# Even ring slots of the weight stream issued by SyncE, odd ones by GpSimd

**Trace summary.** One profiled execution on the slowest core, in us unless ns is written; L12 is line 12 of the kernel. 1 busy time (PEld: TensorE's weight loads), 2 busy tenths in 40 slices (PEclk: granted clock), 3 DMA queues, 4 the chain that ended last, 5 costly groups with the idle time before them and its releaser, 6 DMA issues.

```text
span 606.4 us, 6666 instructions; the slowest of 8 cores (603.4 to 606.4 us)
## 1 busy us (share of the span) xinstructions
PE 421.7 (70%) x2834; PEld 159.8 (26%) x2834; DVE 186.8 (31%) x375; ACT 62.1 (10%) x132; POOL 169.8 (28%) x203
## 2 busy tenths in 40 slices
PE   0499999997767965665566566595456557389774
PEld 0333367675412442001002002021311000053211
DVE  2610000000012220000002001948899999820002
ACT  0202010000113301200001001370210000020000
POOL 4021111211211121111111211320476879507200
PEclk9997989999968995557555756687657885569778
DMA  8999999999999999999999999999999999999991
GB/s 242 336 320 347 331 327 347 341 342 344 327 336 350 346 337 339 327 343 345 343 343 344 325 344 344 344 345 340 315 340 345 345 340 313 350 338 339 337 324 68
DMA packets 29645, 199.45 MB, mean 329 GB/s; under 512 B 4989, under 2 KB 5261, under 8 KB 5393
## 3 DMA queue, kind: packets, MB, share of 16 engines
q0 software_dynamic: 27648, 193.18, 93.8%
q1 hardware_dynamic: 864, 5.51, 2.9%
q10 hardware_dynamic: 1104, 0.35, 0.3%
HBM read 206.92 MB, written 0.26 MB: 342 GB/s over the span
## 4 chain that ended last, share of the span: by engine, by line
DMA 54%; PE 25%; issue 11%; DVE 8%; ACTq 1%; ACT 1%; DVEq 0%; POOLq 0%
DMA ring<-in_peer_v,second_table_rows 8%; DMA ring<-in_battn 8%; DMA ring<-in_gate 7%; DMA ring<-in_v 7%; DMA ring<-in_pleg 7%; DMA ring<-in_wout 7%; DMA ring<-in_wq 6%; PE ps L564 6%; PE ps L645 6%; DVE x_rows L1426 4%; DMA ln_in_cols<-in_ln_in 4%; PE ps L618 3%; PE ps L621 2%; PE ps L578 1%; PE ps L919 1%
## 5 line engine op out<-in xcount | busy, mean ns | idle before, releaser
L564 PE MATMUL ps<-ring,x_t 128*32 128x512 f32 x480 | 79.2, 761 | 40.5 <-DVE bias L1380 29.4
L1426 DVE SCALAR_TENSOR_TENSOR x_rows<-ring,x_rows 128x2048 f32<-128x2048 f32 x32 | 73.2, 2287 | 0.6
L564 PE MATMUL ps<-ring,probs 128*32 128x512 f32 x256 | 47.5, 835 | 30.9 <-DMA ring<-in_wq 16.0
L645 PE MATMUL ps<-x_t,ring 128*128 128x256 f32 x256 | 57.3, 382 | 5.4 <-DMA ring<-in_k 5.3
L547 POOL DMA_INDIRECT ring<-in_peer_v,second_table_rows x32 | 50.4, 1574 | 29.8 <-PE ps L564 16.0
L645 PEld LDWEIGHTS ps<-x_t,ring 128*128 128x128 f32 x256 | 48.0, 190 | 17.7 <-DMA ring<-in_k 8.1
L537 POOL DMA_INDIRECT ring<-in_peer_u,first_table_rows x24 | 41.0, 1706 | 39.3 <-DVE first_table_rows L1356 24.5
L564 PE MATMUL ps<-ring,own_t 128*32 128x512 f32 x256 | 39.6, 719 | 7.4 <-DMA ring<-in_gate 7.4
L564 PE MATMUL ps<-ring,k_t 128*32 128x512 f32 x128 | 26.3, 922 | 17.9 <-DMA ring<-in_wout 17.9
L564 PEld LDWEIGHTS ps<-ring,x_t 128*32 128x32 f32 x480 | 12.4, 122 | 82.8 <-DVE bias L1380 57.6
L504 POOL DMA_DIRECT2D ring<-in_gate x32 | 16.9, 528 | 59.3 <-PE ps L645 25.3
(11 more groups left out here) (286 smaller groups left out, 450.9 us busy)
## 6 DMA issues: line engine op xcount, KB each, us to landing
ring<-in_gate POOLq DMA_DIRECT2D x32, 1024.0 KB, 39.7
ring<-in_wout POOLq DMA_DIRECT2D x16, 1024.0 KB, 44.8
ring<-in_wq POOLq DMA_DIRECT2D x16, 1024.0 KB, 44.3
ring<-in_pleg POOLq DMA_DIRECT2D x16, 1024.0 KB, 43.6
ring<-in_poolq POOLq DMA_DIRECT2D x13, 1024.0 KB, 39.6
ring<-in_k POOLq DMA_DIRECT2D x8, 1024.0 KB, 34.0
ring<-in_bpool POOLq DMA_DIRECT2D x8, 1024.0 KB, 33.6
ring<-in_v POOLq DMA_DIRECT2D x8, 1024.0 KB, 43.7
```

What stands on the lines that cost most here:

```text
L564: r = mm(PS[n * T:(n + 1) * T, bank, :], stationary, RING[:, s, n * QW:(n + 1) * QW], start=start, stop=stop, skip_group_check=True)
L645: r = mm(PS[:, K_BANKS + h // 2, (h % 2) * S:(h % 2 + 1) * S], RING[:, slot_of(unit), c:c + VD], XT[:, k, :], start=(k == 0 and h % 2 == 0 ...
L1426: v.scalar_tensor_tensor(out=PRODUCT, in0=RING[:, slot_of(unit), :], scalar=1.0, in1=XREP, op0=ALU.mult, op1=ALU.mult, accum_out=H[:, j:j ...
```

**Starting point.**

| | us |
|---|---|
| time, median of 3 runs | 610.17 (609.23 to 611.26) |
| profiled execution: span of its slowest core | 606.4 |
| TensorE (PE) busy | 421.7 |
| VectorE (DVE) busy | 186.8 |
| GpSimd (POOL) busy | 169.8 |
| L504, GpSimd idle before dense issues until TensorE was done (by lines L564, L645, L621) | 174.3 + 59.3 + 34.4 |
| chain of waits: last pleg tile, from its issue at 378.86 to its landing | 42.36 |

**Task.**

```python
x = layer_norm(x, ln_in_g, ln_in_b)
h = x @ w_in                      # pool | q | k | v | gates
yp = causal_pool_mixer(h_pool, pool_grp_w, pool_scale)
ya = rms_norm(diff_attention(q1, q2, k1, k2, v, lam, bias), subln_g)
merged = g0 * (yp @ w_branch_pool) + g1 * (ya @ w_branch_attn)
x = layer_norm(ALPHA * x + merged @ w_out, ln1_g, ln1_b)
# PEER: 8 heads, 16 of 128 * 128 single-neuron experts for each token and head
q = x @ peer_wq
ids, gates = product_key_topk(q, keys1, keys2)
f = (gelu(x . peer_u[ids]) * gates) @ peer_v[ids]
e = sigmoid(x @ ple_gate_w) * (p @ ple_w)
x = layer_norm(ALPHA * x + f + e, ln2_g, ln2_b)
```

**Modification.**

`by_sync(n)` picks the tiles of slots 0, 2, ..., 14. SyncE issues these on its own queue, in stream order, after the same wait for the slot; GpSimd issues the rest and, as before, all gathers. The tiles, their slots, their order of use and the waits of their users stay as they were.

```diff
+        def by_sync(n):
+            return n < FIRST_TILES or n % SLOTS % 2 == 0
 
         @block.sync
         def _(sp):
...
             for n in range(FIRST_TILES):
                 sp.dma_start(RING[:, n, :], a["poolq"][n]).then_inc(first_in[n], 16)
+            for n in range(FIRST_TILES, DENSE):
+                if by_sync(n):
+                    wait_slot(sp, n)
+                    sp.dma_start(RING[:, n % SLOTS, :], source(*STREAM[n])).then_inc(raw_in[n % SLOTS], 16)
             sp.wait_ge(out_ready, 1)
...
             for n in range(FIRST_TILES, SLOTS):
-                load(n)
+                if not by_sync(n):
+                    load(n)
...
-                load(n)
+                if not by_sync(n):
+                    load(n)
```

More of the change, by code:

```diff
@@ L480, in wait_unit, with source @@
                     eng.wait_ge(first_in[s], 16)
+        def source(name, m):
+            if name in ("poolq", "k", "v", "gate"):
+                return a[name][m]
+            return a[name][m * P:(m + 1) * P, :]
+        def by_sync(n):
+            return n < FIRST_TILES or n % SLOTS % 2 == 0
         @block.sync
@@ L495, in _ @@
         def _(pool):
[L496 to L499, removed]
             def load(n):
```

**Estimate beforehand.** The prediction took DMA transfers to bound the kernel almost everywhere the change acts, the time being bytes over rate plus start and tail. It summed 610.2 + 0 (rate) + 0 (order) = 610 us, range 605.5 to 616.

**After the run.** Run time went up by 1.9%.

The changed kernel takes 622.42 us (621.44 to 622.72) beside 610.71 us for the kernel before on the same chip: ratio 1.0187, 95% interval 1.0171 to 1.0204, slower by 11.7 us. The profiled execution has a span of 620.9 us, 14.5 us more than the 606.4 of before.

A forecast was written before the change was run, and what follows sets the result against it.

The forecast's parts named there:

- Rate: term 0: Dense stages and whole run: SyncE's and GpSimd's queues cost equally per MB, so splitting tiles between them adds 0 us.
- Order: term 0: Dense stream: neighbouring tiles land in pairs, but some 40 us of queued work keeps both queues fed; 0 us.
- The strongest way to slower: Hand-over: SyncE under-served, pleg's last tiles up to 24 us later, about 10 us empty transfer, 620 us; slower overall 0.28.
- About 13 us are to spare: Hand-over from pleg: first eight gathers hold about 24 us of transfer; ninth waited until 10.5 us after pleg's last landing.

**Why the prediction was wrong.**

The main cause of the 11.7 us: from wout to pleg, the last stages of the dense stream, the dense tiles came from two queues, and the gathers stood in only one of them. TensorE, which takes the tiles in stream order, was therefore late with the results on which the gathers hang: the ids of the experts, for which the first gather waits, came at 399.0 us instead of 385.2, and the row numbers that DVE works out for the ninth gather at 448.4 instead of 430.8. The DMA engines ran dry, for 8.5 us near 445 us and 4.4 us near 562. With GpSimd alone issuing the dense tiles from wout on, and the two queues left in place before that, the kernel took 616.15 us beside 616.11 for the kernel before.

- That DMA transfers bound the kernel, and that GpSimd's issue time was off the path, was right for the dense stages. The change cut GpSimd's dense issues from 128 to 60, and the kernel became slower. Behind the ninth gather it is only half of the truth: before the change DVE was busy for 39.69 of the 40 us from 460 to 500 us, beside full DMA engines.
- "Rate: term 0" was right. The dense stages ran at 337 to 340 GB/s with two queues, at 338 to 342 with all dense tiles on SyncE, and at 338 to 343 before.
- "Order: term 0" is the step that failed. The prediction took it that neighbouring tiles would land in pairs and that this costs nothing while 40 us of work stand queued. They did not land in pairs: SyncE's took 44.6 us from issue to landing and GpSimd's 18.7. The early ones lay in their slots, and TensorE took up the last tile of wout 14.4 us late, at 333.7 us, before any gather was issued. The gap goes with the number of slots, as equal halves would have it: with SyncE on the 8 even slots its tiles of wout took 48.1 us and GpSimd's 21.2; with the slots swapped GpSimd, now with 8, took 46.5 and SyncE 33.2, and the last tile of wout was 6.9 us late. (At the start SyncE's queue also holds x and three more tiles; what that adds was not tried by itself.) Queued bytes keep the engines busy; they don't put TensorE where it was in the stream. In the dense stages that is free. It is paid at the first result that something else waits for.
- The strongest way to slower had the right place and nearly the right size (620 us for 622.4 measured), with half of its mechanism. It wanted SyncE's queue to be served less than its share. It got exactly its share, 8.54 MB against 8.45 from 380 to 430 us, and that was enough, as the gathers are up to eight tiles of new work that used to stand behind pleg. This part was shown by itself: with all dense tiles on SyncE the ids were early (380.6 us), pleg's fifteenth tile was used at 442.7 us instead of 421.3, and the kernel took 627.1 us beside 609.4. That the size came so near is in part luck, as the way left out the order of the dense tiles, which was the larger part of the loss.
- "About 13 us are to spare" was too large, and it was counted on one path. The rows were 17.6 us late and the first hole was 8.5 us long, so 9 us were to spare there. (The landing at 421.2 us from which the 13 us were counted was that of pleg's fifteenth tile, not the last; by the last one they would have been more, and the miss larger.) But that was not the last payment. DVE and TensorE took 111.6 us from the first gathered row to the point where the fetches of peer_v go on, and 112.0 us after the change; a late row number comes out at the other end just as late. And the rows hang on a second path that was as tight: a search on DVE that waits for TensorE's work behind pleg's sixth tile. With the slots swapped the chain of waits went that way: that tile was used 13.5 us late, the rows came 11.0 us late, and 7 us were lost.

The traces of all eight cores put the parts side by side (medians over the cores, us from the start of the span; all but the change itself timed beside 609.4 us):

| kernel | ids | rows for the ninth gather | end of the span |
|---|---|---|---|
| before | 382.2 | 426.5 | 604.4 |
| the change | 396.8 | 447.6 | 619.1 |
| slots swapped | 390.8 | 439.4 | 611.0 |
| gathers held until pleg has landed | 395.9 | 441.0 | 613.4 |
| all dense tiles on SyncE | 380.9 | 451.8 | 624.1 |

In all four the span grew by the delay of the rows less some 6 us (5.5 to 6.4). So it is the rows that set the time, and the parts can be read from them. With the gathers held nothing can overtake pleg, and the rows are still 14.5 us late, 8.4 us in the time: that is the order of the dense tiles. The remaining 6.6 us of the rows, and 3 us of the time, are what the gathers take from pleg. On the other chip, with gathers held in both, the rows came at 434.1 us with one queue for the dense tiles and at 445.7 with two. The split is an estimate, since the two effects meet in one wait and each run changes a little of the other.

The Trainium skill, page "DMA: Bandwidth & Descriptors", section "Queues, rings and completion order", says that each DMA engine goes round-robin between the queue rows that have work, a packet at a time. The trace agrees as to the shares: 8.54 and 8.45 MB in the stretch from 380 to 430 us. The same page, section "Issuing engines are not separate DMA queues", says that transfers issued by several engines run on the same 16 DMA engines and that issuing from several saves only issue time. As to the rate the trace agrees: GpSimd was spared 0.53 us for each issue, with 337 to 340 GB/s in the dense stages against 338 to 343 before. But issue time was not all that changed here: the tiles landed in another order, and the kernel became 11.7 us slower.

**What to carry to other kernels.**

- One queue is also an order. Before splitting a stream over two queues, list who consumes it in order and what hangs on its last tile; with equal sharing, whatever the other queue holds is served beside it. A stage that only streams doesn't mind; the hand-over to dependent work does.
- Bytes per second tell nothing of this. Look at the time from issue to landing for each queue, stage by stage (a median over the whole kernel can hide a gap that changes sides), and at when the consumer reaches a given tile.
- Slack has to be counted on every path into the wait, and on the work behind it: a stage in which another engine has no pause hands the delay on. A remedy that waits for a queue to drain can cost as much as it saves: with one long queue of dense tiles, holding the gathers left 10.9 us of empty engines, and that kernel was 9.4 us slower although its rows were on time.

**What the runs showed of the hardware that was not expected.**

- With all dense tiles on SyncE, its issue instruction is no longer short: pleg's sixteen issues took 0.45 to 8.27 us each (median 2.84), while in the changed kernel with 9 of them on SyncE each took 0.33 us. In the row of this kernel (operation, times: shortest/median/longest ns):

```profile
L500 SPq DMA_DIRECT2D ring<-in_pleg x16: 445/2836/8267, 339.6 to 390.5; - x16
```

The issuing engine seems to be held up once much is outstanding in its queue. The runs don't show the limit or the cause, and the rate stayed at 338 to 344 GB/s from 300 to 420 us.

- A queue can run out slowly. With all dense tiles on SyncE and the gathers held, the mean busy share of the DMA engines was 0.69, 0.41, 0.21 and 0.07 in the four windows of 2 us from 418 us on, and the last tile was signalled only near 428 us. With two queues and the gathers held it was shorter: 0.38, 0.03 and 0.00 in the three windows from 418 us on.
